# Gate stage: both one-hots in one VectorE comparison, the scaling split between ScalarE and GpSimd

### Which function is being tuned?

```python
sc, ci = lax.top_k(comb, PEER_TOPK)
e1 = jnp.take_along_axis(i1, ci // PEER_TOPK, axis=-1)
e2 = jnp.take_along_axis(i2, ci % PEER_TOPK, axis=-1)
idx = e1 * PEER_N_KEYS + e2
gate = jax.nn.softmax(sc.astype(jnp.float32), axis=-1)
pre = jnp.einsum("td,thkd->thk", xt, down[idx])
act = (jax.nn.gelu(pre.astype(jnp.float32), approximate=False) * gate).astype(xt.dtype)
return jnp.einsum("thk,thkd->td", act, up[idx])
```

### What does the change do?

One VectorE instruction compares both rows of indices (`e1`, `e2`) of a block with the column of indices, in f32, into OH. The second half of OH is then multiplied by the gates in place: tokens 0 to 3 by ScalarE, 4 to 7 by GpSimd in one instruction. The bf16 tiles ET, OHE and IOTA are gone. GpSimd's loop over `down_lo` ends earlier, and the remaining ones are interleaved with the new `gate_rows`.

```diff
-        OH1 = gate_memory.enter_context(nc.sbuf_tensor("OH1", [P, GB, TB, NK], F32))
-        OHE = gate_memory.enter_context(nc.sbuf_tensor("OHE", [P, GB, NK, TB], BF16))
-        OHG = gate_memory.enter_context(nc.sbuf_tensor("OHG", [P, GB, TB, NK], F32))
-        IOTA = gate_memory.enter_context(nc.sbuf_tensor("IOTA", [P, NK, TB], BF16))
+        OH = gate_memory.enter_context(nc.sbuf_tensor("OH", [P, GB, 2, TB, NK], F32))
...
-                        ins = mm(gate_pair(b)[:, t // 4, :, t % 4], OH1[:, b, t, :], OHG[:, b, t, :])
+                        ins = mm(gate_pair(b)[:, t // 4, :, t % 4], OH[:, b, 0, t, :], OH[:, b, 1, t, :])
...
-                    need("g_mm", l * NB + n + 1)
-                    for t in range(3, TB):
-                        ins = f(OHG[:, b, t, :], OHE[:, b, :, t], ACT.Copy, scale=EF[:, 1, n * TB + t:n * TB + t + 1])
+                    for t in range(TB // 2):
+                        ins = f(OH[:, b, 1, t, :], OH[:, b, 1, t, :], ACT.Copy, scale=EF[:, 2, n * TB + t:n * TB + t + 1])
...
-                step(dve.tensor_copy(IOTA[:], over(cp("iota"), TB)))
...
-                    tt(OHE[:, b], rows(ET[:, tok], NK), IOTA[:], ALU.is_equal).then_inc(S["oe_ready"], 1)
-                    tt(OH1[:, b], over(EF[:, 0, tok], NK), rows(cp("iota"), TB), ALU.is_equal)\
-                        .then_inc(S["oh1_ready"], 1)
-                    dve.wait_ge(S["oe_ready"], turn + (l * NB + n + 1))
-                    tt(OHG[:, b, 0:3, :], OHE[:, b, :, 0:3].rearrange("p e t -> p t e"),
-                       over(EF[:, 1, bass.ds(turn * TB + n * TB, 3)], NK), ALU.mult).then_inc(S["ohp_ready"], 1)
+                    pair = EF[:, 0:2, tok].rearrange("p k (t e) -> p k t e", e=1).broadcast_to([P, 2, TB, NK])
+                    column = cp("iota").rearrange("p (k t e) -> p k t e", k=1, t=1).broadcast_to([P, 2, TB, NK])
+                    tt(OH[:, b], pair, column, ALU.is_equal).then_inc(S["oe_ready"], 1)
...
+                def gate_rows(n):
+
+                    b = n % GB
+                    pool.wait_ge(S["oe_ready"], l * NB + n + 1)
+                    half = OH[:, b, 1, TB // 2:TB, :]
+                    pool.tensor_tensor(half, half, over(EF[:, 2, n * TB + TB // 2:(n + 1) * TB], NK), ALU.mult)\
+                        .then_inc(S["ohp_ready"], 1)
...
-                with pool.Fori(0, AHEAD // 4) as i:
+                with pool.Fori(0, HALF // 4 + 1) as i:
                     for b in range(4):
                         down_lo(b, b % 2, b, i * 4)
-                for b in range(2):
-                    down_lo(AHEAD + b, b, b, 0)
+                for n in range(HALF + 4, HALF + 10):
+                    down_lo(n, n % 2, n % 4, 0)
+                    if n >= HALF + 7:
+                        gate_rows(n - HALF - 7)
+                for n in range(NB):
+                    if n + GB < NB:
+                        gate_rows(n + GB)
+                    if n % 3 == 2 and n < 24:
+                        e = HALF + 10 + n // 3
+                        down_lo(e, e % 2, e % 4, 0)
```

More of the change, by code:

```diff
@@ L234, in build @@
         ACTS = sb("ACTS", P, HALF, T)
-        ET = sb("ET", P, T, dt=BF16)
-        EF = sb("EF", P, 2, T)
+        EF = sb("EF", P, 3, T)
         HHL = sb("HHL", P, 2, KD, T, dt=FR)
@@ L300, in build @@
             gate_mm gate_evac br_mm br_evac wo_mm h2_ready q_mm q_evac
-            sc_mm sc_evac sm_in sm_exp e_ready et_mm et_evac oh1_ready oe_ready oh_ready g_mm g_evac
+            sc_mm sc_evac sm_in sm_exp e_ready et_mm et_evac oe_ready oh_ready g_mm g_evac
             dhi_done dlo_done uhi_done ulo_done ahi_done alo_done hlo_done packed_in gs_done pre_mm gelu_done ohp_ready g1_evac g1_out0 g1_out1 g1_in g1_mul
@@ L930, in gates @@
                     pe.wait_ge(S["g1_evac"], turn + (n + 1))
-                    pe.wait_ge(S["oh1_ready"], turn + (n + 1))
                     pe.wait_ge(S["oh_ready"], turn + (n + 1))
@@ L1783, in _ @@
                     tcc = slice(tc * P, tc * P + m)
-                    dve.tensor_copy(ET[:, tcc], bank[2 + tc][:, P:P + m])
-                    dve.tensor_copy(EF[:, 0, tcc], bank[2 + tc][:, 0:m])
-                    ins = dve.tensor_copy(EF[:, 1, tcc], bank[2 + tc][:, 2 * P:2 * P + m])
+                    for k in range(3):
+                        ins = dve.tensor_copy(EF[:, k, tcc], bank[2 + tc][:, k * P:k * P + m])
                 done(ins, "et_evac", l + 1)
-                step(dve.tensor_copy(IOTA[:], over(cp("iota"), TB)))
                 def one_hot(n, b, turn):
                     tok = bass.ds(turn * TB + n * TB, TB)
-                    tt(OHE[:, b], rows(ET[:, tok], NK), IOTA[:], ALU.is_equal).then_inc(S["oe_ready"], 1)
-                    tt(OH1[:, b], over(EF[:, 0, tok], NK), rows(cp("iota"), TB), ALU.is_equal)\
-                        .then_inc(S["oh1_ready"], 1)
-                    dve.wait_ge(S["oe_ready"], turn + (l * NB + n + 1))
-                    tt(OHG[:, b, 0:3, :], OHE[:, b, :, 0:3].rearrange("p e t -> p t e"),
-                       over(EF[:, 1, bass.ds(turn * TB + n * TB, 3)], NK), ALU.mult).then_inc(S["ohp_ready"], 1)
+                    pair = EF[:, 0:2, tok].rearrange("p k (t e) -> p k t e", e=1).broadcast_to([P, 2, TB, NK])
+                    column = cp("iota").rearrange("p (k t e) -> p k t e", k=1, t=1).broadcast_to([P, 2, TB, NK])
+                    tt(OH[:, b], pair, column, ALU.is_equal).then_inc(S["oe_ready"], 1)
                 def gated(n, b, turn):
```

### Where does the old version spend its time?

The page is one execution under the profiler, slowest core; times in us unless marked ns, Lnnn a source line. Parts: engine busy times, 40 slices in busy tenths (PEclk is TensorE's granted clock), DMA queues, the critical chain, the costliest instruction groups (busy, mean ns, idle before and its releaser), DMA issues.

```text
span 2965.8 us, 55557 instructions
## 1 busy us (share of the span) xinstructions
PE 2742.1 (92%) x20766; PEld 2529.3 (85%) x20766; DVE 1888.9 (64%) x3331; ACT 1127.9 (38%) x1682; POOL 1075.9 (36%) x444
## 2 busy tenths in 40 slices
PE   7899999989987999999988999999999889999997
PEld 5687777889987999999866877778999779999997
DVE  1663562299798554689817526533995975457887
ACT  1312320344487444333303124104445864443332
POOL 0000110478843656433300001004887245663332
PEclk9999999999999999999999999999999999999998
DMA  5222223255544566455452322233555446664543
GB/s 191 101 80 82 103 75 140 88 174 175 170 146 171 199 207 205 155 194 184 143 184 72 104 72 90 88 128 129 170 170 169 152 174 206 198 199 165 195 172 107
DMA packets 145453, 439.50 MB, mean 148 GB/s; under 512 B 62066, under 2 KB 63602, under 8 KB 126772
## 3 DMA queue, kind: packets, MB, share of 16 engines
q1 hardware_dynamic: 132548, 400.84, 39.7%
q10 hardware_dynamic: 12784, 37.00, 3.3%
HBM read 407.10 MB, written 30.15 MB: 147 GB/s over the span
## 4 chain that ended last, share of the span: by engine, by line
PE 61%; DVE 15%; issue 12%; POOL 8%; ACT 2%; DVEq 1%; DMA 0%; POOLq 0%; ACTq 0%; SPq 0%
PE banks L462 60%; POOL DHL L1903 7%; DVE arena L1356 3%; DVE OHE L1356 2%; DVE OHG L1356 2%; DVE ACTS L1356 1%; DVE AHL L1356 1%; ACT arena L983 1%; DVE UHL L1356 1%; POOL arena L1891 1%; DVE hT L1364 1%; DVE arena L1685 0%; DVE arena L1457 0%; DVEq L1356 0%; ACT L983 0%
## 5 line engine op out<-in xcount | busy, mean ns | idle before, releaser
L462 PE MATMUL banks<-HHL,DHL 128*128 128x264 f32 x6816 | 859.4, 287 | 23.6 <-POOL DHL L1903 12.1
L462 PEld LDWEIGHTS banks<-HHL,DHL 128*128 128x128 f32 x6816 | 844.2, 190 | 32.3 <-POOL DHL L1903 16.5
L462 PE MATMUL banks<-AHL,UHL 128*128 128x264 f32 x6144 | 773.3, 286 | 31.6 <-DVE AHL L1356 29.1
L462 PEld LDWEIGHTS banks<-AHL,UHL 128*128 128x128 f32 x6144 | 758.6, 189 | 41.9 <-issue 41.8
L1903 POOL TENSOR_TENSOR DHL<-ring,DHL 128x1024 fp32r<-128x1024 f32 x256 | 657.3, 2572 | 277.8 <-ACT DHL L983 276.0
L1356 DVE TENSOR_TENSOR xT<-xT,banks 128x264 f32<-128x264 f32 x1040 | 402.7, 423 | 388.8 <-PE banks L462 387.9
L462 PE MATMUL banks<-hT,ring 128*128 128x272 f32 (+1 forms) x2048 | 501.8, 403 | 9.7 <-issue 7.9
L1909 POOL TENSOR_TENSOR UHL<-ring,UHL 128x1024 fp32r<-128x1024 f32 x128 | 308.7, 2412 | 538.2 <-ACT UHL L983 538.2
L462 PEld LDWEIGHTS banks<-hT,ring 128*128 128x128 f32 x2048 | 394.4, 196 | 101.7 <-issue 23.1
L983 ACT ACTIVATE UHL<-ring 128x2048 fp32r<-128x2048 f32 x128 | 245.5, 1918 | 509.8 <-PE banks L462 486.7
L983 ACT ACTIVATE arena<-banks 128x264 f32<-128x264 f32 (+6 forms) x226 | 98.7, 455 | 635.9 <-PE banks L462 587.2
(11 more groups left out here) (118 smaller groups left out, 1925.1 us busy)
## 6 DMA issues: line engine op xcount, KB each, us to landing
ring<-down SPq DMA_DIRECT2D x256, 512.0 KB, 3.7
ring<-up SPq DMA_DIRECT2D x128, 1024.0 KB, 4.9
ring<-wm SPq DMA_DIRECT2D x100, 1024.0 KB, 5.0
hT<-second_gates SPq DMA_DIRECT2D x32, 528.0 KB, 4.9
second_gates<-ring ACTq DMA_DIRECT2D x12, 768.0 KB, 3.3
second_gates<-hT ACTq DMA_DIRECT2D x10, 768.0 KB, 3.3
ACTS<-extra_acts SPq DMA_DIRECT2D x2, 2112.0 KB, 9.8
arena<-hs ACTq DMA_DIRECT2D x2, 1280.0 KB, 6.1
```

Source lines behind the costliest of these rows:

```text
L462: return pe.matmul(out, lhsT, rhs, start=start, stop=stop)
```

### What were the times without the change?

| | us |
|---|---|
| time, median of 3 runs | 2968.42 (2968.4 to 2971.78) |
| the profiled execution's own time | 2967.73 |
| its span | 2965.8 |
| busy in the span: PE / VectorE / ScalarE / GpSimd | 2742.1 / 1888.9 / 1127.9 / 1075.9 |
| first to last one-hot of the gate stages (both layers) | 816.5 to 2401.2 |
| busy from 880 to 900 us (layer 0's gate stage): PE / VectorE / ScalarE / GpSimd | 15.86 / 20.00 / 17.66 / 7.16 |

### Did it help?

The edit cost 0.88% of the run time.

The change makes the kernel slower: 2995.05 us median of four runs (2988.39 to 2997.97) against 2969.02 us (2968.4 to 2971.78; one run more than in the table of before), a ratio of 1.0088 (95% interval 1.0075 to 1.0101), or some 26 us. The profiled execution lies at the upper end (2997.97 us); its span of 2996.2 us is 30.4 us above that of before, and the traces place that difference in the two gate stages.

A forecast was written before the change was run, and what follows sets the result against it. VectorE was taken to set the gate stage's pace, with GpSimd's product and its comparison running in turn. About 22.7 us a layer, 45 us for two, taken as 40 after hiding, gave 3008 us, range 2984 to 3030.

The forecast's parts named there:

- the 40 forecast: Whole kernel: about 22.7 us a layer, 45 us for two layers, taken as 40 us because some hides under TensorE.
- this exclusion: Gate stage: GpSimd's 2.40 us subtraction held VectorE's to 2.92 us; likewise the next comparison waits for GpSimd's product.
- The rival of the prediction: Gate stage: no exclusion, VectorE some 2.8 us a block, TensorE limiting, about 2930 us; chance of any faster result 0.13.
- Terms of a quiet block: Gate stage, block without low part: comparison 2.2 + product 1.27 + handover 0.1 = 3.57 us instead of 3.09.
- The 0.1 us for a handover: Gate stage, each block: 0.1 us added to comparison and product, which were expected to run in turn.
- Three blocks with a low part: Gate stage: three blocks including one GpSimd low part of 2.39 us take 13.1 us instead of 10.83.
- the start of the stage: Gate stage's start and end: TensorE sets the pace there, so some of the 45 us hides; 40 us taken.
- 22.7 in each: Gate stage of each layer: 8 x 2.3 + 9 x 0.48 = about 22.7 us added.
- The relief of the other engines: Gate stage: VectorE loses the bf16 comparison and three tokens' scaled rows; ACT scales four tokens instead of five, off the path.

### Why was the prediction right, and which terms were off?

The forecast was slower, 3008 us with a range of 2984 to 3030; 2995.05 us was measured. The change itself was worth 26 us against the 40 forecast.

- Main cause: GpSimd's new product and VectorE's comparison, both reading operands from SBUF, exclude each other. With the product left out and all else of the change kept, the kernel took 2954.56 us, 0.44% less than the kernel before; with the product it takes 0.88% more. With the product replaced by GpSimd writes of the same length (1.00 us), which read nothing from SBUF, it took 2954.49 us. In the kernel after, a comparison due while a product is running shows 2.75 us instead of 2.28, and a product that ran while VectorE stood idle took as long as one beside a comparison (1.05 and 1.04 us): one waits, they do not share. The prediction had taken this exclusion from a subtraction of VectorE that began under one of GpSimd and ended about 1.1 us after it; that reading carried over to the new pair.
- The Trainium skill (SBUF — State Buffer, "Who interferes with whom") says that a VectorE instruction with two SBUF inputs contends with a GpSimd instruction that reads SBUF, and not with one that only writes it. The traces agree with both halves: a comparison beside the product shows 2.75 us, one beside a GpSimd memset 2.28 us.
- The rival of the prediction, that the two would not exclude each other, that TensorE would then set the pace and the time would fall to about 2930 us, is refuted by the same runs. Its price was too bold as well, as the 2954 us of these two runs show: without the product three blocks with a low part (GpSimd's subtraction for a weight tile) went from 10.83 to 10.00 us, not to a little over 9, since the low part still stops one comparison in three.
- Terms of a quiet block, one without a low part: the comparison was forecast as about 2.2 us and measured 2.28. The product was forecast as 1.27 us, from an addition of two full 128x512 tensors, and measured 1.04. The 0.1 us for a handover is not there; the next comparison starts 0.05 us earlier than the sum of the two would have it. So a quiet block takes 3.27 us and not 3.57, 0.18 us more than before instead of 0.48. Of the three terms the product's was the furthest off.
- Three blocks with a low part were forecast at 13.1 us, 2.3 more than before. In the middle of the stage twelve blocks with four low parts took 47.03 us (861.43 to 908.46), 11.76 us for three, 0.93 more than before. This was the largest error of the sum, an estimated 11 us a layer over the eight such threes. Twelve comparisons, twelve products and four low parts of 2.36 us add up to 49.3 us by the durations that they have undisturbed. The time is within 5% of that sum, so nearly all of this stretch goes to one engine or the other, with a little overlap where they change.
- What the prediction had the wrong way round was the start of the stage. It expected some of the cost to hide there under TensorE. In fact the first products queue up with low parts still to be made there, TensorE stands up to 3.34 us for a late product, and VectorE then for TensorE. From the fourth to the eighth comparison layer 0 took 19.85 us after the change and 13.95 before, 5.9 more; its other 25 blocks lost only 9.1 us (97.22 against 88.09). With the product left out these first four blocks took 12.33 us. A lower clock adds to it: behind the wait of 3.34 us TensorE's granted clock was 0.50 (1.2 GHz), where before the change it was 1.00, and sixteen of its products took 3.75 us instead of 2.02. No run separates the late products from the lower clock.
- The two errors, too much for the blocks with a low part and nothing for the start, partly cancel: 15.0 and 16.0 us in the two layers instead of 22.7 in each. So the sign was right for the reason given, but that the time came out within 13 us of the forecast is in part luck.
- The relief of the other engines was real but could not pay for the product. VectorE's is worth 0.29 us a block once the product is gone (2.80 us instead of 3.09). ScalarE's busy time fell by 61.4 us; what that was worth by itself no run shows.

### What carries over to other kernels?

Before work is moved from a saturated VectorE to an idle GpSimd, add up, over one period, all VectorE instructions with two SBUF inputs and all GpSimd instructions that read SBUF: in these traces they run one after another (47.03 us for a sum of 49.3), and GpSimd's low busy share (7.16 of 20 us here) is no free room for work that reads SBUF. Overlap was seen between GpSimd's product and the VectorE multiplication with an operand in PSUM (0.67 us beside the product), and between GpSimd's writes and a VectorE comparison (2.28 us). And if the moved piece sits between VectorE and TensorE, a GpSimd instruction ahead of it in that queue can delay TensorE too (2.51 and 3.34 us here), which the durations of single instructions do not show.

### What did the runs show of the hardware?

- Two GpSimd memsets of 128x512 f32 took 0.53 us each and left a simultaneous VectorE comparison at its 2.28 us; a product of the same size that reads SBUF took 1.04 us and held the next comparison 0.47 us (2.75 us).
- GpSimd's 128x512 product by a broadcast column of gates took 1.04 us at the median, an addition of two full tensors of that size 1.275 us.
- Which engine gets its turn when both wait is not settled. In the kernel before, a GpSimd low part that began inside a comparison usually waited through the next VectorE instruction too (3.67 us instead of 2.4); twice in layer 0, near the start of the stage, VectorE's next instruction waited instead (2.99 and 2.94 us instead of 0.83). No run tells these apart.
- In the kernel after, TensorE's granted clock was 0.50 (1.2 GHz) from 837 to 841 us, after it had stood 3.34 us for a product, and 1.00 again from 844 to 848 us, after it had been busy since 837.20 us. After a wait of 2.51 us it stayed at 1.00 (891.8 to 897.2 us).
